# Sixteen heads of attention beside dense products: the order of values and turns in a round, in two stages

### What is the reference?

```python
def sliding_window_attention(q, k, v, sinks):
    ...
        s = jnp.einsum('bqhgd,bkhd->bhgqk', qi, kb) * scale + bias
        m = jnp.maximum(jnp.max(s, axis=-1, keepdims=True), sink)
        p = jnp.exp(s - m)
        denom = jnp.sum(p, axis=-1, keepdims=True) + jnp.exp(sink - m)
        return jnp.einsum('bhgqk,bkhd->bqhgd', p / denom, vb)
...
def fox_mixer(q, k, v, f_raw, f_bias, q_norm_w, k_norm_w):
    ...
        logits = jnp.einsum('bhqd,bhkd->bhqk', qh[:, :, start:end], kh[:, :, :end]) * scale
        logits = logits + cum[:, :, start:end, None] - cum[:, :, None, :end]
        causal = (start + jnp.arange(Q_BLOCK))[:, None] >= jnp.arange(end)[None, :]
        p = jax.nn.softmax(jnp.where(causal, logits, -jnp.inf), axis=-1)
        outs.append(jnp.einsum('bhqk,bhkd->bhqd', p, vh[:, :, :end]))
...
def conv_gated_mlp(x, w_up, conv_w, conv_b, w_down):
    h = causal_depthwise_conv(x @ w_up, conv_w, conv_b)
    gate, val = jnp.split(h, 2, axis=-1)
    return (jax.nn.silu(gate) * val) @ w_down
```

### What was edited?

In both stages the values product of round g-2 is issued directly behind the dense products and ahead of the turns of round g-1. The waits, the work and the orders of the other engines are the same.

```diff
--- before.py
+++ after.py
@@ -1223,6 +1223,8 @@
                     if g < X_STEPS:
                         scores(g)
                     fill(g)
+                    if g >= 2:
+                        values(g - 2)
                     if 1 <= g <= X_STEPS:
                         turn(g - 1)
                     if g + 1 < X_STEPS:
@@ -1232,8 +1234,6 @@
                             x_norm_job(2 * (it + 1) + g % 3)
                         else:
                             x_turn_v(it + 1)
-                    if g >= 2:
-                        values(g - 2)
                 for s in (xo + 2, xo + 3):
                     woven(s, 0, 48, lambda k: chunk(mix_lo, k), lambda k: chunk(mix_lo, 4 + k), out_ready(4))
 
@@ -1363,12 +1363,12 @@
                     if r < C_ROUNDS:
                         scores(r)
                     fill(r)
+                    if r >= 2:
+                        values(r - 2)
                     if 1 <= r <= C_ROUNDS:
                         turn(r - 1)
                     if r % 2 == 0 and r // 2 + 1 < C_PAIRS:
                         norm_job(1 + r // 2 + 1)
-                    if r >= 2:
-                        values(r - 2)
                 for s in (o + 2, o + 3):
                     woven(s, 0, 48, lambda k: c_hi_chunk(4 + k), lambda k: c_lo_chunk(4 + k), out_ready(4))
```

### What did one profiled run look like?

The page is one execution under the profiler, slowest core; times in us unless marked ns, Lnnn a source line. Parts: engine busy times, 40 slices in busy tenths (PEclk is TensorE's granted clock), DMA queues, the critical chain, the costliest instruction groups (busy, mean ns, idle before and its releaser), DMA issues.

```text
span 1878.5 us, 24415 instructions
## 1 busy us (share of the span) xinstructions
PE 1861.9 (99%) x8998; PEld 1496.9 (80%) x8998; DVE 1187.6 (63%) x1841; ACT 795.6 (42%) x1200; POOL 146.7 (8%) x108
## 2 busy tenths in 40 slices
PE   8999999999999999999999999999999999999999
PEld 6767888888887788888888887888777788888887
DVE  5786677357647866763566498675666667643762
ACT  4365443233435754432334343422577544322441
POOL 2022100000021010000000101121211010000000
PEclk9999999999999999999999999999999999999999
DMA  6112222322231122223222322435433222223223
GB/s 218 68 54 70 100 90 74 111 107 90 84 106 57 46 90 90 89 89 112 90 100 75 128 90 92 141 132 179 139 129 113 68 90 89 82 97 112 90 78 101
DMA packets 38305, 185.99 MB, mean 99 GB/s; under 512 B 4384, under 2 KB 4768, under 8 KB 23504
## 3 DMA queue, kind: packets, MB, share of 16 engines
q1 hardware_dynamic: 38080, 184.90, 29.0%
q10 hardware_dynamic: 144, 0.02, 0.0%
HBM read 176.42 MB, written 8.49 MB: 98 GB/s over the span
## 4 chain that ended last, share of the span: by engine, by line
PE 92%; DVE 5%; ACT 2%; issue 1%; DMA 1%; SPq 0%; DVEq 0%; ACTq 0%
PE banks L751 55%; PE banks L1254 22%; PE banks L802 5%; PE banks L1168 1%; PE banks L1193 1%; PE banks L1179 1%; DVE w_lo L1952 1%; PE banks L1302 1%; DVE tmp L2344 1%; PE banks L1331 1%; PE banks L1267 1%; ACT w_hi L1408 1%; DVE w_lo L2205 1%; PE banks L1314 1%; PE banks L927 1%
## 5 line engine op out<-in xcount | busy, mean ns | idle before, releaser
L751 PE MATMUL banks<-xn_hi,w_hi 128*128 128x512 f32 x1240 | 481.3, 392 | 6.4 <-ACT w_hi L1916 6.0
L751 PE MATMUL banks<-xn_hi,w_lo 128*128 128x512 f32 x1240 | 478.1, 390 | 0.0
L751 PE MATMUL banks<-xn_lo,w_hi 128*128 128x512 f32 x1240 | 478.1, 390 | 0.0
L1408 ACT ACTIVATE w_hi<-raw 128x2048 fp32r<-128x2048 f32 (+2 forms) x134 | 228.3, 1704 | 228.2 <-PE banks L751 194.1
L1952 DVE TENSOR_TENSOR w_lo<-raw,w_hi 128x2048 fp32r<-128x2048 f32 (+2 forms) x134 | 273.8, 2044 | 46.7 <-ACT w_hi L1408 46.2
L751 PEld LDWEIGHTS banks<-xn_hi,w_hi 128*128 128x128 f32 x1240 | 233.2, 188 | 57.5 <-ACT w_hi L1916 6.4
L751 PEld LDWEIGHTS banks<-xn_lo,w_hi 128*128 128x128 f32 x1240 | 233.1, 188 | 49.8 <-issue 1.4
L751 PEld LDWEIGHTS banks<-xn_hi,w_lo 128*128 128x128 f32 x1240 | 233.1, 188 | 48.8 <-DVE w_lo L2730 0.4
L1470 ACT ACTIVATE tmp<-scaled_h,par 128x512 f32<-128x512 f32 x132 | 100.6, 809 | 349.7 <-DVE scaled_h L1997 349.6
L1997 DVE TENSOR_TENSOR scaled_h<-banks,token_rs 128x512 f32<-128x512 f32 x132 | 85.0, 686 | 185.7 <-PE banks L751 165.4
L1254 PE MATMUL banks<-xn_hi,w_hi 128*128 128x512 f32 x400 | 161.3, 403 | 0.6 <-DVE big L2047 0.6
(11 more groups left out here) (281 smaller groups left out, 2571.5 us busy)
## 6 DMA issues: line engine op xcount, KB each, us to landing
raw<-weights SPq DMA_DIRECT2D x115, 1024.0 KB, 4.9
raw<-weights SPq DMA_DIRECT2D x24, 768.0 KB, 4.4
raw<-weights SPq DMA_DIRECT2D x24, 640.0 KB, 3.9
big<-scratch SPq DMA_DIRECT2D x40, 256.0 KB, 4.4
att<-scratch SPq DMA_DIRECT2D x16, 256.0 KB, 4.3
scratch<-stage SPq DMA_DIRECT2D x12, 256.0 KB, 4.3
scratch<-con SPq DMA_DIRECT2D x12, 256.0 KB, 2.2
out<-x SPq DMA_DIRECT2D x4, 512.0 KB, 4.0
```

The costliest lines, as they stand in the source:

```text
L751: return pe.matmul(psum[:, 2 * p + m, :], w[:, at_:at_ + P], x_part(k), start=start, stop=stop)
L1408: act.activation(w_hi[:, sl], raw[:, sl], ACT.Identity).then_inc(hi_done, 1)
```

### What were the times without the change?

| | |
|---|---|
| median of three runs | 1880.48 us |
| the profiled execution, time and span | 1880.28 us, 1878.5 us |
| TensorE busy | 1861.9 us (99%) |
| VectorE, ScalarE, GpSimd busy | 1187.6, 795.6, 146.7 us |
| granted TensorE clock | 1.0 |
| TensorE's share of the chain that ended last | 92% |
| values products, line 1193 and line 1331 | 22.8 us in 320, 15.8 us in 224 |
| turns, line 1179 and line 1314 | 21.5 us in 160, 14.9 us in 112 |

### What was predicted before the run?

TensorE was taken to bound both stages. Shape changes (4 to 6 us) and output waits (0 to 3 us), against at most 0.7 us of removed waits, gave 1885.5 us, 5 us more, range 1881.5 to 1890.5 us.

### Faster or slower?

The edit cost 0.8% of the run time.

The kernel takes 1895.74 us after the change (1894.41 to 1896.4) against 1880.61 us before it, measured in the same rounds: 15.1 us more, a ratio of 1.008 with a 95% interval of 1.0068 to 1.0092. The range of the forecast ended at 1890.5 us.

The account below looks back on a forecast made before the run.

Parts of the forecast that it names:

- the first reason: In 38 rounds of both stages, one more change of the weights' shape, 0.10 to 0.15 us each: 4 to 6 us more.
- the second reason: The first values product of a pair waits for the output of the pair before: 0 to 3 us over the pairs.
- TensorE is the bound: In both stages TensorE is busy for 99% of the span; removed waits win at most 0.7 us.
- up to 1 us: Wait for a pair's output where the copies, later by the values product (0.88 us), delay VectorE; about 0.1 us otherwise.
- The strongest way to the other side: Shape change hidden behind the short turns, and the copies' longer lead lets every round run without a wait: 1879.8 us.

### Why was the prediction wrong in size?

The direction was right, and so was the first reason, one more change of the weights' shape in each round. The forecast of 1885.5 us, 5 us more, missed because the second reason was taken for a small one, and it was the main one: the first values product of a pair of heads now waits for VectorE to read out the pair before. Of the 15.6 us between the profiled executions before and after, 9.1 us are waits, 4.8 us the new order of the products, and by estimate 1.7 us a stretch at the lower granted clock.

- That TensorE is the bound and that there was next to no wait to remove: right. The attention stages had waits of 0.7 us each before, and the change could win little more than that.
- That the new order has one more change of the weights' shape in each of 38 rounds, at 0.10 to 0.15 us, 4 to 6 us in all: right. A round of the forgetting attention took 2.63 us from its last dense product to the next scores before, and 2.78 us after, and what waits and clock leave of the 15.6 us between the profiled executions is 4.8 us, 0.13 us a round. With the waits nearly all taken out, by an earlier output on VectorE or by earlier weights on ScalarE, the changed order took 1885.82 and 1884.34 us, 5.1 and 3.7 us over the kernel before; with the values moved only between turns and mask, which has the extra change in 29 rounds, it took 1884.09 us, 3.4 us over. The Trainium skill, "TensorEngine Tiling (Array Packing)", under Key Properties, says that changing the tiling mode drains the TensorE. The trace agrees that such a change costs time: 0.32 us from the start of the last dense product to that of the values, where a product of the same shape as the one before it starts after 0.23 us. What the engine does in between no row shows.
- That the wait for the pair's output, which frees the bank for the next pair, costs 0 to 3 us: this is the step that failed. The mechanism was the right one, the term was mis-sized. It is the main cause of the measured outcome. TensorE waited 10.1 us in the two stages for it (3.1 us of them put down to it by the times, 0.10 us behind the end of the output) where it had waited 0.7 us, and with the output moved to the head of VectorE's round, ahead of scaling and maxima, the changed kernel went from 1895.74 to 1885.82 us, while the same move in the kernel before gave 1879.86 us against 1880.68 us, hardly a gain.
- Where the sizing went wrong: it was made from one round of the forgetting attention. For that round "up to 1 us" was right, 1.06 us came. But two more rounds of that stage waited, 0.5 and 1.5 us, so that 3.1 us came there alone. And the second mixer has the same wait once per pair, and there the slack was smaller: in its round 12, in the kernel before, the output ended only 0.05 us before the values started. The waits in that stage came to 7.0 us (5.9 at the values and 1.1 at the dense products), single ones up to 2.46 us. The two shifts add up: in round 12 the values came 1.50 us earlier and the output 1.01 us later.
- The forecast had no term for the clock. Behind one of the waits, of 1.94 us, and 1.4 us of work the granted clock fell from 1.0 to 0.5 for 3.4 us, by estimate 1.7 us of the loss; whether the wait brought it down is open.
- Why the output came later: the turns, now behind the values, end later; ScalarE copies the turned probabilities and only then rounds the next weights' high part; VectorE takes the low part ahead of its maxima and output. The Trainium skill, "TensorE: Matmul & The Clock Gate", in Architectural detail, calls the queues of ScalarE and VectorE strict FIFO, and the rows agree: in round 12 VectorE stood idle for 2.16 us until 654.33 us for the high part, although the last exponential that the scaling behind it needs had been read out at 651.78 us, and only after the low part did it take the scaling and the maxima. With the high part put ahead of the copy the changed kernel took 1884.34 us, 11.4 us less.
- The strongest way to the other side, that the longer lead of the copies would let every round run without a wait, had the lead the wrong way round. From the turns to the values that take their copies it fell from 7.51 to 5.45 us in one round of the forgetting attention. The copies were in time all the same; what was late was the bank that the values write to. What the turns gained was one wait of 0.3 us in the forgetting attention, which is gone.

How much of the 11.4 us belongs to the later turn and how much to the earlier values was not separated over the whole kernel; only round 12 is split above.

### What carries over to other kernels?

Before a product is moved forward on an engine that never waits, list everything that it waits for, its destination's release included, and take the slack of each from every stage that the edit touches: one round of one stage said 1 us, and the other stage had 0.05 us of slack in a round that then waited 2.46 us. Follow what is pushed back as well: a turn that ends 1 us later reached, through the copy and the in-order queues of two engines, the very output that the moved product needs. When a reordering loses, look for the consumer's queue before undoing it: putting one ScalarE piece ahead of another gave back 11.4 of 15.1 us. Read the granted clock in stretches as well: a mean of 0.999 hid 3.4 us at half the clock.

### What did the runs show of the hardware?

A change of the weights' shape between short products has a price even where nothing waits. The values' twelve pieces started 0.32 us behind the last dense product of 512 columns, against 0.23 us between equal shapes, and eight turns took 0.94 us behind the values (1432.91 to 1433.85) against 0.87 us behind dense products (1420.26 to 1421.13). With the same products in another order a round differed by 0.11 to 0.15 us.

The granted clock fell from 1.0 to 0.5 for 3.4 us, 1.4 us after TensorE had taken up work behind an idle stretch of 1.94 us; in an earlier idle stretch of 2.46 us and behind it the clock stayed at 1.0.
